# Mixture-of-experts stage of a hybrid encoder block: gate and up weights side by side, rows turned by a strided read, scatter row numbers written one block later

## The chip, the cores and the metric

The kernel runs on one core of a Trainium2 chip. The metric is the time of one execution in microseconds (us), the median of three runs. Engines are named as in the profile: PE is the matrix engine (PEld its weight loads), DVE the vector engine, ACT the scalar engine, POOL the engine that issues indirect transfers, SP the queue that issues plain transfers.

## What is computed

One encoder block: projections, stick-breaking attention, RWKV-7 time mixing, an output product, and then a mixture of experts, which is the part that this change touches. Everything is float32.

```python
D_MODEL = 1024; SEQ = 2048; N_GROUPS = 4; EXPERTS_PER_GROUP = 8   # 32 experts
TOP_K = 2; D_EXPERT = 512

def hierarchical_moe(h, w_rg, w_re, w_g, w_u, w_d):
    group_logits = hf @ w_rg                 # the best of 4 groups
    exp_logits = (hf @ w_re)                 # the best 2 of its 8 experts
    ...
    def expert_block(args):
        xb, e = args
        return (silu(xb @ w_g[e]) * (xb @ w_u[e])) @ w_d[e]
    ...
    y = sum over the two slots of a token of out[slot] * gate
```

h is the normalised row of each of the 2048 tokens; w_g and w_u are 1024 x 512 and w_d is 512 x 1024 for each expert, 2 MB each, 6 MB an expert.

## The kernel before

The kernel goes through its stages one after the other: projection and attention, time mixing, then `mix_out_and_route` (output product, second norm, router logits, ranks), `place_slots` (a table of row numbers) and `run_experts`. The last one is the stage in which most of the change lies.

**Blocks.** The rows of an expert are cut into blocks of 32 (`ROWS`). A block keeps all 128 partitions busy by cutting the 1024 features of a row into 4 quarters: a gathered tile `xg` holds 32 rows x 4 quarters on the partitions and 256 features on the free axis. DVE turns it in 32 x 32 squares (`turn_rows`, L2318) into `xT`, whose chunk k (32 columns) is the stationary operand of the products. Because of this, which feature lies on which partition of `xT` depends on how the turn reads `xg`, and the weights and the stored h2 have to be laid out to fit. In the kernel before, the turn reads `xg` in order, and h2 was written permuted by `by_quarter` in `mix_out_and_route` (four instructions of 256 columns for a tile, L1924); the router weights `w_r` are loaded in the same permuted order by 16 small transfers.

**A block on PE.** `gate_up` runs `project` twice (L2246): 32 products of 128 columns into `gate_ps` and then 32 into `up_ps`, each product in one of four 32-column strips of the array. `down` (L2260) runs 16 products of 256 columns into `y_ps`. Each appears twice in the trace, since a float32 product takes two passes. The order is software-pipelined by one block: gate_up(b), down(b-1), gate_up(b+1), down(b), and so on.

**A block on the other engines.** ACT computes silu of `gate_ps` (L2303) as soon as the gate product is done, then copies the previous block's `y_ps` into `y[j]` (`copy_y`, L2297); before it overwrites `y[j]` it waits until the scatter of two blocks before has landed (`stored[j]`). POOL gathers rows (L2207) three to four blocks ahead and scatters each finished `y[j]` into the output with an addition (`add`, L2215), for which it waits for the row numbers `put[j]` (`rows_known`) and for the copy. `take`, `put`, `y`, `xg` have two buffers each; `xT`, `h`, `hT` and every PSUM bank have one. DVE does this in one_block(b), strictly in this order:

```python
dve.tensor_copy(gate[j], ...)                 # L2326
dve.wait_ge(up_done, b + 1)
turn_rows(1 - j, i + j)                       # L2318, rows of block b+1
next_rows(1 - j, b + 3)                       # L2314
dve.wait_ge(silu_ready, b + 1)
dve.scalar_tensor_tensor(h, sil, gate[j], up_ps)   # L2332, its end releases gate_up(b+1)
dve.wait_ge(y_done, b)
dve.transpose(hT, h)                          # L2336, its end releases down(b)
number_rows(b, j, i)                          # waits for scatter(b-2), then L2323: put[j]
```

**Weights.** `ExpertWeights` keeps three slots of 6 MB (one of them in the tile `high`). When the last block of expert e is done, SP issues the refill for expert e+3: four transfers of 512 KB for gate, four for up, four for down, in this order. Gate and up go to 128 partitions, 4 KB of one partition in a piece. Each of the four down transfers goes to one quarter, 32 partitions, with four pieces of 4 KB for each. PE's code for the experts is a loop over three experts, so it jumps back once in three experts; inside, each expert has a loop over its blocks.

Of the kernel before, what the change touches and what calls it, by code (L numbers as in the profile page):

```python
# [24 lines left out]
P = 128  # L25
# [1626 lines left out]
class ExpertWeights:  # L1652


    def __init__(self, nc, ctx, program, w_g, w_u, w_d):
        sb, _, sem = makers(nc, ctx, program)
        self.dram = (w_g, w_u, w_d)
        self.wg, self.wu, self.wd = [], [], []
        for s in range(SLOTS - 1):
            self.add_slot(sb, s)  # L1660
        self.gu_loaded = [sem(f"gu_loaded{s}") for s in range(SLOTS)]
        self.d_loaded = [sem(f"d_loaded{s}") for s in range(SLOTS)]

    def add_slot(self, sb, s, home=None):
        if home is None:
            self.wg.append(sb(f"wg{s}_", [P, KT, FF]))
            self.wu.append(sb(f"wu{s}_", [P, KT, FF]))
        else:
            self.wg.append(home[:, 0:KT * FF].rearrange("p (k f) -> p k f", f=FF))
            self.wu.append(home[:, KT * FF:2 * KT * FF].rearrange("p (k f) -> p k f", f=FF))  # L1670
        self.wd.append(sb(f"wd{s}_", [P, FF // P, D]))

    def load(self, sp, turn, s, part=None):

        w_g, w_u, w_d = self.dram
        e = turn % N_GROUPS * PER_GROUP + turn // N_GROUPS
        for x, (to, src) in enumerate(((self.wg, w_g), (self.wu, w_u))):
            if part in (None, x):  # L1680
                rows = src[0, bass.ds(e, 1), :, :].rearrange("o (p k) f -> p (o k) f", p=P)
                for k in range(0, KT, 2):
                    sp.dma_start(to[s][:, k:k + 2, :], rows[:, k:k + 2, :]).then_inc(self.gu_loaded[s], 16)
        if part in (None, 2):
            rows = w_d[0, bass.ds(e, 1), :, :].rearrange("o (q k p) d -> q p (o k) d", q=4, k=FF // P)
            for q in range(4):
                sp.dma_start(self.wd[s][q * ROWS:(q + 1) * ROWS, :, :], rows[q]).then_inc(self.d_loaded[s], 16)


class MixOut:  # L1690
# [20 lines left out]
    def products(self, pe, s, half, ks):  # L1711
# [3 lines left out]
        if half == 1 and k == KT - 1:  # L1715
            done.then_inc(self.mixed, 1)


def by_quarter(row, q):


    return row[:, q * 256:(q + 1) * 256].rearrange("t (p k) -> t k p", k=KT)


def mix_out_and_route(nc, program, E_all, ranks, gates, totals, x, norm2_gain, w_rg, w_re, experts, mix, ps, x1_dram, h2_dram):


    with ExitStack() as ctx:
# [42 lines left out]
        with nc.Block() as block:  # L1771
            @block.sync
            def _(sp):
# [14 lines left out]
                mix.load_rows(sp, 3, 1)  # L1788
                for j in range(4):
                    for cols, src in ((slice(0, N_GROUPS), w_rg), (slice(N_GROUPS, NL), w_re)):  # L1790
                        rows = src[0].rearrange("(q p h j) c -> j h p q c", q=4, p=32, h=2, j=4)
                        for h in range(2):
                            sp.dma_start(w_r[32 * j:32 * j + 32, h::2, cols], rows[j, h]).then_inc(weights, 16)

# [43 lines left out]
            def _(pe):  # L1838
# [13 lines left out]
                def one_tile(t, s, n, first, last):  # L1852
# [12 lines left out]
                    if first:  # L1865
                        pe.wait_ge(weights, 256)
                    pe.wait_ge(hT_copied, CREDIT + t + 1)
# [36 lines left out]
            def _(dve):  # L1904
# [8 lines left out]
                def norm(t, s, n):  # L1913
# [8 lines left out]
                    dve.drain()  # L1922
                    for q in range(4):
                        done = dve.scalar_tensor_tensor(h2[:, s, q * 256:(q + 1) * 256].rearrange("t (k p) -> t k p", k=KT), by_quarter(x_t[:, s, :], q),  # L1924
                                                        rstd[:, :], by_quarter(gain[:, :], q), ALU.mult, ALU.mult)
                    done.then_inc(h2_ready, 1)

# [207 lines left out]
def run_experts(nc, program, n_blocks, first_block, n_pairs, from_all, to_all, gate_all, experts, h2_dram, out):  # L2135
# [8 lines left out]
    with ExitStack() as ctx:  # L2144
        sb, pb, sem = makers(nc, ctx, program)
        FT = FF // P
        QUARTERS = [slice(q * ROWS, (q + 1) * ROWS) for q in range(4)]
        wg, wu, wd = experts.wg, experts.wu, experts.wd
        gu_loaded, d_loaded = experts.gu_loaded, experts.d_loaded
# [9 lines left out]
        warm = sb("warm7", [P, 1])  # L2159
        gate_ps, up_ps, y_ps = [pb(n, [P, 512]) for n in ("gate_ps7", "up_ps7", "y_ps7")]  # L2160
        names = "rows_known h_ready gate_done up_done silu_ready hT_ready y_done y_copied".split()
        rows_known, h_ready, gate_done, up_done, silu_ready, hT_ready, y_done, y_copied = [sem(f"p7_{n}") for n in names]
        gathered = [sem(f"p7_gathered{j}") for j in range(2)]
# [26 lines left out]
        with nc.Block() as block:  # L2190
# [51 lines left out]
            def _(pe):  # L2242
                def project(to_ps, w, done):
                    for k in range(KT):
                        for q in range(4):
                            last = pe.matmul(to_ps[QUARTERS[q], 0:P], xT[:, k * ROWS:(k + 1) * ROWS], w[:, k, q * P:(q + 1) * P],  # L2246
                                             start=(k == 0), stop=(k == KT - 1))
                    last.then_inc(done, 1)

                def gate_up(b, s):  # L2250
                    pe.wait_ge(h_ready, b + 1)
                    project(gate_ps, wg[s], gate_done)
                    project(up_ps, wu[s], up_done)

                def down(b, s):
                    pe.wait_ge(hT_ready, b + 1)
                    pe.wait_ge(y_copied, b + CREDIT)
                    for k in range(FT):
                        for q in range(4):
                            last = pe.matmul(y_ps[QUARTERS[q], 0:256], hT[:, k * ROWS:(k + 1) * ROWS], wd[s][:, k, q * 256:(q + 1) * 256],  # L2260
                                             start=(k == 0), stop=(k == FT - 1))
                    last.then_inc(y_done, 1)
# [29 lines left out]
            def _(act):  # L2292
# [6 lines left out]
                def one_block(b, j, i, first):  # L2299
                    if j == 0:  # L2300
                        act.activation(warm[:, :], gate_all[:, 0:1], ACT.Silu)
                    act.wait_ge(gate_done, b + 1)
                    act.activation(sil[:, :], gate_ps[:, 0:P], ACT.Silu).then_inc(silu_ready, 1)  # L2303
                    if not first:
                        copy_y(b - 1, 1 - j, i - 1 + j)
# [6 lines left out]
            def _(dve):  # L2312
# [3 lines left out]
                def turn_rows(j, i):  # L2316
                    dve.wait_ge(gathered[j], i * 16 + 16)  # L2317
                    dve.transpose(xT[:, :], xg[j][:, :])  # L2318

# [5 lines left out]
                def one_block(b, j, i, first):  # L2325
                    dve.tensor_copy(gate[j][:, :], gate_all[:, bass.ds(b, 1)])  # L2326
                    dve.drain()
                    dve.wait_ge(up_done, b + 1)  # L2328
                    turn_rows(1 - j, i + j)
                    next_rows(1 - j, b + 3)  # L2330
                    dve.wait_ge(silu_ready, b + 1)
                    dve.scalar_tensor_tensor(h[:, :], sil[:, :], gate[j][:, :], up_ps[:, 0:P], ALU.mult, ALU.mult).then_inc(h_ready, 1)  # L2332
                    dve.drain()  # L2333
                    if not first:
                        dve.wait_ge(y_done, b)
                    dve.transpose(hT[:, :], h[:, :]).then_inc(hT_ready, 1)  # L2336
                    number_rows(b, j, i)

# [3 lines left out]
                next_rows(0, 2).then_inc(h_ready, 1)  # L2342
                pairs_of_blocks(dve, pairs_of(dve), one_block)


# [59 lines left out]
```

## Time and profile before

| | |
|---|---|
| median of 3 runs | 3112.17 us (3100.03 to 3113.31) |
| the profiled execution | 3115.87 us, span of its core 3114.1 us |
| granted PE clock, mean over the span | 0.95 |
| PE / PEld / DVE / ACT / POOL busy | 88% / 60% / 39% / 28% / 26% |
| instructions | 103696 |
| moved by transfers | 371.28 MB, mean 119 GB/s |

The shares are means over stages that differ. The stage of the experts begins at 2074 us, when SP issues the third expert's weights, and lasts to the end of the span, a third of the whole. Idle time of an engine counts only where PE waits for it, since PE is the engine that the stage keeps busiest.

### The profile page before, as it was taken

The page shows a single profiled execution, that of the slowest core. Times are in us where ns is not written, and L with a number is a line of the kernel's source. Part 1 is how long each engine was busy: PE and PEld are TensorE (multiplying, and loading weights), DVE is VectorE, ACT ScalarE, POOL GpSimd, SP SyncE. Part 2 cuts the span into 40 slices and gives each one's busy share as a digit, 9 for nine tenths or more (in the row PEclk, how much of TensorE's full clock was granted, in tenths as well). Part 3 has the DMA queues.
Part 4 walks back from the last instruction along what each step waited for, and adds up shares of the span by engine and source line. Part 5 has one row for each costly group of instructions (what it writes and reads, how often), then busy time and mean ns, then how long its engine had stood idle before and what let it go on. Part 6 is the DMA issues. An engine that isn't in the chain of part 4 may idle for free. (4 is left out here: it accounts for less than half of the span.)

```text
span 3114.1 us, 103696 instructions
## 1 busy us (share of the span) xinstructions
PE 2732.7 (88%) x45126; PEld 1866.7 (60%) x45127; DVE 1227.8 (39%) x2580; ACT 880.7 (28%) x1768; POOL 805.7 (26%) x815
## 2 busy tenths in 40 slices
PE   8999999999999996888888899948787878878778
PEld 4444444444666665777777455537666667667666
DVE  2323221115888875676666244441111111112111
ACT  1112100003666665554544234411010100101011
POOL 0000300000111005656555000024333333333334
PEclk9999999999999998999999999969898988889988
DMA  3212131113022110111120265337878887889783
GB/s 126 68 51 67 56 113 47 54 61 94 5 69 66 29 72 28 34 48 38 37 55 20 86 189 192 120 104 204 257 205 239 238 219 200 228 250 267 214 259 65
DMA packets 208684, 371.28 MB, mean 119 GB/s; under 512 B 35233, under 2 KB 135073, under 8 KB 205698
## 3 DMA queue, kind: packets, MB, share of 16 engines
q1 hardware_dynamic: 180642, 328.72, 34.1%
q0 software_dynamic: 27744, 38.03, 6.6%
q8 instruction: 255, 4.18, 0.6%
q14 instruction: 43, 0.35, 0.0%
HBM read 296.17 MB, written 70.52 MB: 118 GB/s over the span
## 5 line engine op out<-in xcount | busy, mean ns | idle before, releaser
L712 DVE TENSOR_TENSOR_SCAN h_all<-h_all 128x512 f32<-128x512 f32 (+3 forms) x320 | 345.7, 1128 | 70.0 <-ACT h_all L664 43.5
L2246 PE MATMUL gate_ps<-wg_,xT 128*32 128x128 f32 x6336 | 224.0, 300 | 138.6 <-issue 72.4
L344 PE MATMUL ps<-low,high 128*128 128x512 f32 x768 | 336.7, 595 | 2.4 <-issue 2.4
L2207 POOL DMA_INDIRECT xg<-h,take x146 | 144.6, 991 | 604.7 <-DVE h L2332 540.5
L2246 PEld LDWEIGHTS gate_ps<-wg_,xT 128*32 128x32 f32 x6336 | 198.0, 121 | 171.8 <-issue 79.7
L2260 PE MATMUL y_ps<-wd_,hT 128*32 128x256 f32 x4608 | 277.9, 380 | 4.6 <-issue 4.1
L344 PEld LDWEIGHTS ps<-low,high 128*128 128x128 f32 x768 | 144.3, 191 | 172.8 <-issue 172.8
L2215 POOL DMA_INDIRECT out<-y,put x144 | 228.8, 1589 | 63.4 <-issue 52.9
L1713 PE MATMUL ps<-high 128*128 128x512 f32 x512 | 232.5, 605 | 11.6 <-DMA high<-mixT 11.2
L690 POOL TENSOR_SCALAR_AFFINE_SELECT h_all<-h_all 128x256 f32<-128x256 f32 x64 | 39.5, 617 | 705.0 <-ACT h_all L664 704.9
L2297 ACT COPY y<-y_ps 128x256 f32<-128x256 f32 x144 | 53.7, 373 | 548.2 <-PE y_ps L2260 409.0
L2246 PE MATMUL up_ps<-wu_,xT 128*32 128x128 f32 x6336 | 202.5, 281 | 0.0
L2260 PEld LDWEIGHTS y_ps<-wd_,hT 128*32 128x32 f32 x4608 | 146.1, 110 | 81.7 <-issue 4.7
L444 PE MATMUL ps<-h_all,w_first 128*128 128x512 f32 x448 | 193.6, 592 | 0.0
L2323 DVE COPY put<-to_all 128x1 int32 (+1 forms) x144 | 20.6, 143 | 431.8 <-DMA out<-y,put 431.6
L2246 PEld LDWEIGHTS up_ps<-wu_,xT 128*32 128x32 f32 x6336 | 186.1, 115 | 1.5
L664 ACT ACTIVATE h_all<-ps 128x1024 f32<-128x1024 f32 (+3 forms) x160 | 143.6, 898 | 152.8 <-PE ps L617 152.6
L2318 DVE STREAM_TRANSPOSE xT<-xg 128x256 f32<-128x256 f32 x145 | 64.6, 446 | 294.9 <-PE up_ps L2246 270.3
L628 PEld LDWEIGHTS ps<-ident,h_all 128*128 128x128 f32 x1088 | 116.3, 141 | 107.2 <-DVE h_all L712 75.5
L1713 PEld LDWEIGHTS ps<-high 128*128 128x128 f32 x512 | 95.5, 193 | 118.7 <-issue 117.9
L444 PE MATMUL ps<-h_all,low 128*128 128x512 f32 x384 | 165.8, 592 | 0.0
L628 PE MATMUL ps<-ident,h_all 128*128 128x128 f32 x1088 | 155.1, 281 | 4.5 <-DVE h_all L712 4.1
(318 smaller groups left out, 4559.0 us busy)
## 6 DMA issues: line engine op xcount, KB each, us to landing
wd_<-in_w_exp_down SPq DMA_DIRECT2D x128, 512.0 KB
wg_<-in_w_exp_gate SPq DMA_DIRECT2D x88, 512.0 KB
wu_<-in_w_exp_up SPq DMA_DIRECT2D x88, 512.0 KB
high<-in_w_exp_gate SPq DMA_DIRECT2D x40, 512.0 KB
high<-in_w_exp_up SPq DMA_DIRECT2D x40, 512.0 KB
pT<-low SPq DMA_DIRECT2D x13, 1024.0 KB, 3.9
rkv<-pT SPq DMA_DIRECT2D x96, 128.0 KB, 2.5
high<-in_x SPq DMA_DIRECT2D x16, 512.0 KB, 4.1
```

Of the source, the lines that this page charges most:

```text
L344: done = pe.matmul(qkv_ps[:, part, :], hT[:, s, k, :], w_sb[:, k, part * SBW:(part + 1) * SBW], start=(k == 0), stop=(k == KT - 1))
L444: last = pe.matmul(p_ps[:, s, g, :], w[s][:, k, :], h_all[:, k, g * GT:(g + 1) * GT], start=(k == 0), stop=(k == KT - 1))
L628: last = pe.transpose(prodT_ps[h][:, b * P:(b + 1) * P], prod[:, n % KEPT, h, b * P:(b + 1) * P], ident[:, :])
L664: act.activation(keep[:, n % KEPT, :, 0:w], z_ps[n % 2][:, :, 0:w], ACT.Sigmoid, scale=-SCALE).then_inc(kept, 1)
L712: dve.tensor_tensor_scan(prod[:, n % KEPT, h, 0:w][:, ::-1], rows, rows, so_far, ALU.mult, ALU.bypass).then_inc(scanned, 1)
L1713: done = pe.matmul(self.ps[:, s, half, :], self.rows[:, s, k, :], self.w[:, k, half * 512:(half + 1) * 512], start=(k == 0), stop=(k == KT ...
L2207: pool.indirect_dma_start(out=xg[j][:, :], out_offset=None, in_=h2_quarters[:, :], in_offset=bass.IndirectOffsetOnAxis(ap=take[j][:, 0:1], ...
L2215: pool.indirect_dma_start(out=out_quarters[:, :], out_offset=bass.IndirectOffsetOnAxis(ap=put[j][:, 0:1], axis=0), in_=y[j][:, :], in_offs ...
L2246: last = pe.matmul(to_ps[QUARTERS[q], 0:P], xT[:, k * ROWS:(k + 1) * ROWS], w[:, k, q * P:(q + 1) * P], start=(k == 0), stop=(k == KT - 1))
L2260: last = pe.matmul(y_ps[QUARTERS[q], 0:256], hT[:, k * ROWS:(k + 1) * ROWS], wd[s][:, k, q * 256:(q + 1) * 256], start=(k == 0), stop=(k = ...
L2297: act.copy(y[j][:, :], y_ps[:, 0:256]).then_inc(y_copied, 1)
L2318: dve.transpose(xT[:, :], xg[j][:, :])
```

## The change

Five edits that belong together:

- `ExpertWeights`: one tile `gate_up[s]` holds gate and up side by side ([P, KT, 2, FF]), so that the pieces of a transfer into it are 2 KB instead of 4 KB. The down weights are loaded with partition p holding rows 4p to 4p+3, in four transfers of one k each, every one of them to all 128 partitions.
- `gate_up` on PE: one product of 256 columns (128 of gate, 128 of up) for each k and quarter instead of two of 128; one PSUM bank `gu_ps` and one semaphore `gu_done` instead of two each. ACT's silu now waits for both products.
- `turn_rows` and the turn of `h`: the same transpose, reading with a stride of 8 elements (`xg`) or 4 (`h`).
- `mix_out_and_route`: h2 is written in natural order by one instruction of 1024 columns instead of four of 256 with strided reads; the router weights come in 2 transfers instead of 16.
- DVE's `number_rows`: written for block b-1 at the end of one_block(b), and once more behind the loop.

```diff
-            self.wg.append(sb(f"wg{s}_", [P, KT, FF]))
-            self.wu.append(sb(f"wu{s}_", [P, KT, FF]))
+            self.gate_up.append(sb(f"gate_up{s}_", [P, KT, 2, FF]))
...
-                    sp.dma_start(to[s][:, k:k + 2, :], rows[:, k:k + 2, :]).then_inc(self.gu_loaded[s], 16)
+                    sp.dma_start(self.gate_up[s][:, k:k + 2, x, :], rows[:, k:k + 2, :]).then_inc(self.gu_loaded[s], 16)
...
-            rows = w_d[0, bass.ds(e, 1), :, :].rearrange("o (q k p) d -> q p (o k) d", q=4, k=FF // P)
-            for q in range(4):
-                sp.dma_start(self.wd[s][q * ROWS:(q + 1) * ROWS, :, :], rows[q]).then_inc(self.d_loaded[s], 16)
+            rows = w_d[0, bass.ds(e, 1), :, :].rearrange("o (p k) d -> p (o k) d", p=P)
+            for k in range(FF // P):
+                sp.dma_start(self.down[s][:, k, :], rows[:, k, :]).then_inc(self.d_loaded[s], 16)
...
-                for j in range(4):
-                    for cols, src in ((slice(0, N_GROUPS), w_rg), (slice(N_GROUPS, NL), w_re)):
-                        rows = src[0].rearrange("(q p h j) c -> j h p q c", q=4, p=32, h=2, j=4)
-                        for h in range(2):
-                            sp.dma_start(w_r[32 * j:32 * j + 32, h::2, cols], rows[j, h]).then_inc(weights, 16)
+                sp.dma_start(w_r[:, :, 0:N_GROUPS], w_rg[0].rearrange("(k p) c -> p k c", p=P)).then_inc(weights, 16)
+                sp.dma_start(w_r[:, :, N_GROUPS:NL], w_re[0].rearrange("(k p) c -> p k c", p=P)).then_inc(weights, 16)
...
-                    for q in range(4):
-                        done = dve.scalar_tensor_tensor(h2[:, s, q * 256:(q + 1) * 256].rearrange("t (k p) -> t k p", k=KT), by_quarter(x_t[:, s, :], q),
-                                                        rstd[:, :], by_quarter(gain[:, :], q), ALU.mult, ALU.mult)
-                    done.then_inc(h2_ready, 1)
+                    dve.scalar_tensor_tensor(h2[:, s, :], x_t[:, s, :], rstd[:, :], gain[:, :], ALU.mult, ALU.mult).then_inc(h2_ready, 1)
...
-                def project(to_ps, w, done):
-                    for k in range(KT):
-                        for q in range(4):
-                            last = pe.matmul(to_ps[QUARTERS[q], 0:P], xT[:, k * ROWS:(k + 1) * ROWS], w[:, k, q * P:(q + 1) * P],
-                                             start=(k == 0), stop=(k == KT - 1))
-                    last.then_inc(done, 1)
-
-                def gate_up(b, s):
-                    pe.wait_ge(h_ready, b + 1)
-                    project(gate_ps, wg[s], gate_done)
-                    project(up_ps, wu[s], up_done)
+                def gate_up(b, s):
+                    pe.wait_ge(h_ready, b + 1)
+                    for k in range(KT):
+                        for q in range(4):
+                            last = pe.matmul(gu_ps[QUARTERS[q], 0:2 * P].rearrange("t (x f) -> t x f", x=2), xT[:, k * ROWS:(k + 1) * ROWS],
+                                             w_gu[s][:, k, :, q * P:(q + 1) * P], start=(k == 0), stop=(k == KT - 1))
+                    last.then_inc(gu_done, 1)
...
-                    act.wait_ge(gate_done, b + 1)
-                    act.activation(sil[:, :], gate_ps[:, 0:P], ACT.Silu).then_inc(silu_ready, 1)
+                    act.wait_ge(gu_done, b + 1)
+                    act.activation(sil[:, :], gu_ps[:, 0:P], ACT.Silu).then_inc(silu_ready, 1)
...
-                    dve.transpose(xT[:, :], xg[j][:, :])
+                    dve.transpose(xT[:, :].rearrange("p (k t) -> p k t", k=KT), xg[j][:, :].rearrange("t (p k) -> t k p", k=KT))
...
-                    dve.transpose(hT[:, :], h[:, :]).then_inc(hT_ready, 1)
-                    number_rows(b, j, i)
+                    dve.transpose(hT[:, :].rearrange("p (k t) -> p k t", k=FT), h[:, :].rearrange("t (p k) -> t k p", k=FT)).then_inc(hT_ready, 1)
+                    if not first:
+                        number_rows(b - 1, 1 - j, i - 1 + j)
...
+                last = last_pair(dve)
+                number_rows(last * 2 + 1, 1, last)
```

## Rows read from the trace of the kernel before

**Rows 1.** Busy time by engine, PE clock, DMA share, GB/s, whole expert stage.
```profile
2082.00:3104.00 1022.00, 827.53 (x23040) 697.87 (x23040) 186.90 (x865) 103.70 (x359) 369.75 (x287) 0.91 0.80 221
```

**Rows 2.** Waits, 2080 us to the end: waiting line, releaser, total us, times, longest.
```profile
DVE put L2323 <- DMA out<-y,put: 431.6, 103, 9.0
...
ACT y L2297 <- DMA out<-y,put: 139.2, 24, 7.0
...
PE gate_ps L2246 <- DVE h L2332: 116.3, 47, 5.6
...
PE gate_ps L2246 <- issue: 72.4, 9, 9.3
```

**Rows 3.** Timeline of one block at full pitch: start us, duration us, engine, instructions.
```profile
2405.14 1.92 PE L2246 MATMUL gate_ps<-wg_,xT 128*32 128x128 f32 x64
...
2405.47 0.37 ACT L2297 COPY y<-y_ps 128x256 f32<-128x256 f32 x1 [3.65 <-PE y_ps L2260]
...
2407.14 0.28 ACT L2303 ACTIVATE sil<-gate_ps 128x128 f32<-128x128 f32 x1 [1.30 <-PE gate_ps L2246]
...
2408.63 1.90 PE L2260 MATMUL y_ps<-wd_,hT 128*32 128x256 f32 x32
2408.99 0.45 DVE L2318 STREAM_TRANSPOSE xT<-xg 128x256 f32<-128x256 f32 x1 [3.19 <-PE up_ps L2246]
...
2409.39 0.33 DVE L2332 SCALAR_TENSOR_TENSOR h<-sil,gate,up_ps 128x128 f32<-128x128 f32 x1
2410.14 1.87 PEld L2246 LDWEIGHTS gate_ps<-wg_,xT 128*32 128x32 f32 x64
2410.36 1.92 PE L2246 MATMUL gate_ps<-wg_,xT 128*32 128x128 f32 x64
```

**Rows 4.** Timeline: two scatters and the waits for them, during a refill.
```profile
2406.68 1.59 POOL L2215 DMA_INDIRECT out<-y,put  x1 [0.39 <-issue]
...
2414.97 0.16 DVE L2323 COPY put<-to_all 128x1 int32 x1 [4.05 <-DMA out<-y,put]
```
```profile
2418.72 1.59 POOL L2215 DMA_INDIRECT out<-y,put  x1 [0.30 <-issue]
...
2429.51 0.15 DVE L2323 COPY put<-to_all 128x1 int32 x1 [7.02 <-DMA out<-y,put]
...
2431.22 3.64 PE L2246 MATMUL gate_ps<-high,xT 128*32 128x128 f32 x64 [3.89 <-DVE h L2332]
```

**Rows 5.** SP's last issues of a refill; windows of 1 us (last figures: DMA share, GB/s).
```profile
2078.13 2.11 SPq L1687 DMA_DIRECT2D wd_<-in_w_exp_down  x4
```
```profile
22.00:23.00 1.00, 1.00 (x4) 0.52 (x3) 0.00 (x0) 0.00 (x0) 0.00 (x0) 1.00 1.04 385
2083.00:2084.00 1.00, 1.00 (x24) 0.93 (x20) 0.00 (x0) 0.00 (x0) 0.25 (x1) 0.50 1.04 418
2091.00:2092.00 1.00, 1.00 (x48) 1.00 (x42) 0.00 (x0) 0.28 (x1) 0.00 (x0) 1.00 1.04 209
```

**Rows 6.** Timeline: a refill's first issue, and two waits of PE named issue.
```profile
2372.26 2.18 SPq L1683 DMA_DIRECT2D high<-in_w_exp_gate  x4
```
```profile
2397.84 2.58 PE L2246 MATMUL gate_ps<-wg_,xT 128*32 128x128 f32 x44 [8.91 <-issue]
```
```profile
2706.88 3.19 PEld L2246 LDWEIGHTS gate_ps<-wg_,xT 128*32 128x32 f32 x64 [4.23 <-issue]
```

**Rows 7.** DVE groups by form: count, busy us, mean ns, idle before.
```profile
L2318 DVE STREAM_TRANSPOSE xT<-xg 128x256 f32<-128x256 f32 x145 | 64.6, 446 | 294.9 <-PE up_ps L2246 270.3 <-issue 17.4 <-DMA xg<-h,take 7.2
...
L2336 DVE STREAM_TRANSPOSE hT<-h 128x128 f32<-128x128 f32 x144 | 44.9, 312 | 88.4 <-PE y_ps L2260 83.5
...
L1924 DVE SCALAR_TENSOR_TENSOR h_t<-x_t,rstd,gain 128x256 f32<-128x256 f32 x64 | 39.3, 676 | 1.2
...
L1251 DVE SCALAR_TENSOR_TENSOR yn<-yn,vecs,bonus 128x256 f32<-128x256 f32 x32 | 18.9, 630 | 1.4
...
L1917 DVE TENSOR_TENSOR x_t<-x_t,ps 128x1024 f32<-128x1024 f32 x16 | 19.5, 1221 | 9.5 <-DMA x_t<-in_x 7.5 <-issue 1.9
```

More of the change, by code:

```diff
@@ L1657, in __init__ @@
         self.dram = (w_g, w_u, w_d)
-        self.wg, self.wu, self.wd = [], [], []
+        self.gate_up, self.down = [], []
         for s in range(SLOTS - 1):
@@ L1665, in add_slot @@
         if home is None:
-            self.wg.append(sb(f"wg{s}_", [P, KT, FF]))
-            self.wu.append(sb(f"wu{s}_", [P, KT, FF]))
-        else:
-            self.wg.append(home[:, 0:KT * FF].rearrange("p (k f) -> p k f", f=FF))
-            self.wu.append(home[:, KT * FF:2 * KT * FF].rearrange("p (k f) -> p k f", f=FF))
-        self.wd.append(sb(f"wd{s}_", [P, FF // P, D]))
+            self.gate_up.append(sb(f"gate_up{s}_", [P, KT, 2, FF]))
+        else:
+            self.gate_up.append(home[:, 0:2 * KT * FF].rearrange("p (k x f) -> p k x f", x=2, f=FF))
+        self.down.append(sb(f"down{s}_", [P, FF // P, D]))
     def load(self, sp, turn, s, part=None):
@@ L1678, in load @@
         e = turn % N_GROUPS * PER_GROUP + turn // N_GROUPS
-        for x, (to, src) in enumerate(((self.wg, w_g), (self.wu, w_u))):
+        for x, src in enumerate((w_g, w_u)):
             if part in (None, x):
@@ L1716, in products @@
             done.then_inc(self.mixed, 1)
-def by_quarter(row, q):
-    return row[:, q * 256:(q + 1) * 256].rearrange("t (p k) -> t k p", k=KT)
 def mix_out_and_route(nc, program, E_all, ranks, gates, totals, x, norm2_gain, w_rg, w_re, experts, mix, ps, x1_dram, h2_dram):
@@ L1865, in one_tile @@
                     if first:
-                        pe.wait_ge(weights, 256)
+                        pe.wait_ge(weights, 32)
                     pe.wait_ge(hT_copied, CREDIT + t + 1)
@@ L2147, in run_experts @@
         QUARTERS = [slice(q * ROWS, (q + 1) * ROWS) for q in range(4)]
-        wg, wu, wd = experts.wg, experts.wu, experts.wd
+        w_gu, w_d = experts.gate_up, experts.down
         gu_loaded, d_loaded = experts.gu_loaded, experts.d_loaded
@@ L2159, in run_experts @@
         warm = sb("warm7", [P, 1])
-        gate_ps, up_ps, y_ps = [pb(n, [P, 512]) for n in ("gate_ps7", "up_ps7", "y_ps7")]
-        names = "rows_known h_ready gate_done up_done silu_ready hT_ready y_done y_copied".split()
-        rows_known, h_ready, gate_done, up_done, silu_ready, hT_ready, y_done, y_copied = [sem(f"p7_{n}") for n in names]
+        gu_ps, y_ps = [pb(n, [P, 512]) for n in ("gu_ps7", "y_ps7")]
+        names = "rows_known h_ready gu_done silu_ready hT_ready y_done y_copied".split()
+        rows_known, h_ready, gu_done, silu_ready, hT_ready, y_done, y_copied = [sem(f"p7_{n}") for n in names]
         gathered = [sem(f"p7_gathered{j}") for j in range(2)]
@@ L2259, in down @@
                         for q in range(4):
-                            last = pe.matmul(y_ps[QUARTERS[q], 0:256], hT[:, k * ROWS:(k + 1) * ROWS], wd[s][:, k, q * 256:(q + 1) * 256],
+                            last = pe.matmul(y_ps[QUARTERS[q], 0:256], hT[:, k * ROWS:(k + 1) * ROWS], w_d[s][:, k, q * 256:(q + 1) * 256],
                                              start=(k == 0), stop=(k == FT - 1))
@@ L2327, in one_block @@
                     dve.drain()
-                    dve.wait_ge(up_done, b + 1)
+                    dve.wait_ge(gu_done, b + 1)
                     turn_rows(1 - j, i + j)
@@ L2331, in one_block @@
                     dve.wait_ge(silu_ready, b + 1)
-                    dve.scalar_tensor_tensor(h[:, :], sil[:, :], gate[j][:, :], up_ps[:, 0:P], ALU.mult, ALU.mult).then_inc(h_ready, 1)
+                    dve.scalar_tensor_tensor(h[:, :], sil[:, :], gate[j][:, :], gu_ps[:, P:2 * P], ALU.mult, ALU.mult).then_inc(h_ready, 1)
                     dve.drain()
```

## Prediction

> **What bounds the kernel now.** I read the windows of the expert stage first, then the waits in it, then one block on the timeline, then the transfers. In the window of the stage [rows 1] the reader is to see three figures: 1022 us long, PE busy 827.5 of them, granted clock 0.91. One block at full pitch [rows 3] is 2405.14 to 2410.36, 5.22 us, gapless on PE: gate and up 3.49, down 1.73. There are 144 blocks (one turn each, and one ahead [rows 7]), so the products alone need 144 x 5.22 = 752 us. The stage thus loses 1022 - 827.5 = 194 us to an idle PE and 827.5 - 752 = 76 us to products at the lower clock (1.2 instead of 2.4 GHz) after such idle times.
>
> The waits [rows 2] split the 194: 116 us for DVE's h, 72 us in nine waits named "issue"; of the 5 or 6 left over I count 4 as a tenth of these, 76 in all. The first has a cause one step further back: DVE sat 431.6 us, 103 times, before writing `put`, waiting for a scatter. On the timeline [rows 4] the scatter issued at 2406.68 releases `put` at 2414.97, 8.3 us later, and the one at 2418.72 at 2429.51, 10.8 us later; the next gate product starts at 2431.22 after 3.89 us of idle and takes 3.64 instead of 1.92 us at the low clock.
>
> How long may a scatter take before it costs? The copy of y starts at 2405.47 and its scatter is issued at 2406.68, 1.2 us on [rows 3, 4]. `put` of two blocks later is written after the next block's copy, and from a late `put` to PE's next load are 1.71 us (2429.51 to 2431.22). At full pitch that load starts at 2410.14, 4.67 us after the copy. So 5.22 + 4.67 - 1.71 - 1.2 = 7.0 us. Both scatters shown take more.
>
> The refill itself has two speeds [rows 5]. While gate and up stream into 128 partitions the queues move 418 GB/s; while the four down transfers, each to 32 partitions, are under way, 209 GB/s with the engines just as busy (share 1.04). 4.2 MB at the one and 2.1 MB at the other are 10 + 10 us. The longest scatters lie in the second half: the longest wait of `put` is 9.0 us [rows 2] and the wait starts about 3.8 us after the issue (2429.51 - 7.02 - 2418.72), so up to 12.8 us.
>
> **Part by part.**
>
> *Row numbers one block later.* `put(b-1)` is written behind hT(b), when y of b-1 is just being copied, so POOL gets both at once and loses nothing. The scatter that `put` waits for is one block older, so the limit goes from 7.0 to 12.2 us, past nearly all of the range 8.3 to 12.8. What is late next: ACT's copy, which waits for the same scatter for its y buffer (139 us, 24 times [rows 2]). It has to be done before the next down product, which starts 3.16 us after a punctual copy; less the copy itself that leaves 2.7. So a single scatter may take 10.44 + 2.7 - 1.2 = 11.9 us, and all of them in a row 10.44 - 1.2 = 9.2. Queued behind that copy on ACT is only the next silu.
>
> *Down weights to 128 partitions.* The transfer takes the shape that gate and up have now (4 KB pieces, 128 partitions), so I price it at their 418 GB/s: 5 us instead of 10 per refill, and the scatters in it go from 10.8 to about the 8.3 of the first half, under 9.2. With both edits the 116 us of PE's waits go; I leave 12 for single late scatters: -104.
>
> *Clock.* PE drops to 1.2 GHz after idle times. Those that stay are the start and the ten waits named issue (below); one costs 6.4 - 3.5 = 2.9 us (the gate loads at 2706.88 take 3.19, and up as much again), 11 x 2.9 = 32. With 2 for what is left of the scatter waits, 34 of the 76 stay: -42.
>
> *The waits named issue.* They come once in three experts, where PE's code jumps back, and are none of the change's subject. I read them as instruction loads that queue with the refill: the one at 2397.84 began 16.7 us after its refill's first issue and ended 25.6 us after it, when the refill was through; with no refill under way it is 4.2 us [rows 6]. After the change the refills end some 5 us earlier, but PE also reaches the jump earlier. An expert with four blocks is still in the refill at the jump, one with five or more is not: I take 3 of 9 down to 4.2: -10. Ends: 0, and -34 if all go to 4.2. The gate and up code is half as many instructions; if that spares the load, all 76 and their clock go.
>
> *One product for gate and up.* A 256-column pair runs at the pitch of the down products: 2 x 1.73 = 3.46 against 3.49, so 0.03 x 144: -4. Halving the weight loads is worth nothing, since they lie under the products. Silu starts now when both are done; it takes 0.28 us and runs beside the turn of 0.45 [rows 3], which DVE has to do first: 0. If the turn were ahead of time, silu would cost its 0.28.
>
> *2 KB pieces.* The first weights of the kernel come in pieces of 2 KB at 385 GB/s [rows 5], 8% under the 418; that is 0.9 us of a refill, hidden: 0.
>
> *Strided turns.* The trace has no strided transpose. A turn costs 134 ns for 128 more elements (446 - 312) [rows 7], about 1.05 ns each. The nearest row is the h2 instruction, which reads both inputs at this very stride of 8: 676 ns, against 630 for one of the same shape read in order. So the low end is 0.05 us, and a second cycle for each of the 256 elements, 0.27, is what I take at worst as usual; both are under PE's slack, for h ends at 2409.72 and PE's next load starts at 2410.14 [rows 3], 0.42 less a hand-over that I put at 0.06, so 0.36: 0. hT's turn is wanted only after a whole gate and up, 3.49 us. Beyond the slack each 0.1 us costs 14 us. The Trainium skill ("SBUF — State Buffer", section "Door 1: The DMA port swizzle") says that SBUF is read in lines of 16 bytes, and that accesses which move to a new line each time pay a penalty; it gives no size. By that rule every element of these turns pays, since the stride is 32 bytes; the h2 row, with its 46 ns, hardly agrees.
>
> *Router and h2.* One instruction of 1024 columns should take what the addition of that size takes, 1.22 us, to 1.35, in place of four at 39.3 / 64 = 0.61 (2.46) [rows 7]. PE has a queue of output products in front of it for all tiles but the last: -1. The router weights were there before the first logits: fewer issues on SP only let the expert weights start earlier: 0.
>
> Sum: -104 - 42 - 10 - 4 - 1 = -161 on 3115.9 of the profiled execution, 2955. That execution lies 3.7 over the median of the runs, so 2951; I say 2950.
>
> **Rivals.**
>
> A, the sum above. For it: the waits are regular and their cause is in the trace twice.
>
> B, the waits for instructions shrink with the code. All at 4.2 us gives -24 more, all gone with their clock -66 and -27. Between 2925 and 2857, say 2885. Against it: the wait without traffic is 4.2 us, which looks like latency and not size.
>
> C, strided turns cost more than the slack. At four cycles for an element the turn takes 0.45 + 0.8 us, 0.44 over the slack, +63 us: 3015. Against it: the h2 row. The rule of the Trainium skill's page "SBUF — State Buffer" on lines of 16 bytes would make this the outcome if its penalty were that large.
>
> D, the wait moves on instead of going: the 2 KB pieces run at only the 209 GB/s of the down transfers now, a refill is 20 + 5 us and more with the scatters' share, as long as an expert of 4.5 blocks (23.5 us). Scatters stay at 11 to 12 us, over the 9.2 that ACT's copy allows in a row. Half of the gain goes: 3040. Against it: the 385 GB/s.
>
> E, slower than before. The same strided turn, now at 2.1 us or more (0.45 + 0.36 + 180 / 144 = 2.06 is where gain and loss cancel by 0.5%), which is eight cycles for an element. At nine, 2.6 us, the kernel takes 3190. Nothing in the rows is near that.
>
> F, no change: the stage is held by something that both kernels share, such as the total traffic. Against it: 1022 us at 221 GB/s [rows 1] are 226 MB, which at 385 GB/s need 590 us, well under 752.
>
> **How the numbers follow.** A 0.60, B 0.12, C 0.12, D 0.09, E 0.04, F 0.03. The likeliest is A, 2950, its own range 2915 to 2990. For 8 in 10 I go down into B (2870) and up through C (3025), which leaves out D, E, F and a part of B. About 0.5%, 16 us, is what a measurement of this kernel can tell from none: faster 0.92 (A to D, less a little), same 0.03, slower 0.05.
>
> **What would show it.** Right: DVE's wait before `put` falls from 431 us to under 60; a scatter issued late in a refill lands in 8 to 9 us; PE's wait for h under 25 us; no window of a refill near 209 GB/s; gate-up-down at 5.19 us; PE busy in the stage near 780; the waits named issue about 60 to 70 us and now the largest loss. Wrong: a turn over 0.8 us and PE waiting for h by the same small amount in every block (C, E); ACT's y waiting for scatters in most blocks (D); waits named issue gone (B). What would make the number wrong most easily is the price of the instruction loads, which no row shows under the new traffic.

## The result, and the profile after

| | before | after |
|---|---|---|
| median of 8 runs each | 3109.34 us (3096.54 to 3113.43) | 2845.37 us (2842.35 to 2848.51) |
| the profiled execution | 3115.87 us | 2849.61 us |
| ratio | | 0.9159, 95% interval 0.9142 to 0.9175 |

The change takes 264 us off. The prediction said 2950 with a range of 2870 to 3025: the direction was right and the time lies 25 us below the range.

The window of the expert stage of the changed kernel answers to [rows 1]. Its columns are the same: busy time by engine, then granted PE clock, DMA share and GB/s.

```profile
2080.00:2840.00 760.00, 751.12 (x13800) 461.77 (x13792) 217.82 (x863) 103.86 (x359) 370.28 (x287) 1.00 0.90 294
```

PE is busy for 751 of 760 us, at full clock; before it was 827.5 of 1022 at 0.91. The transfers move about the same bytes (223 and 226 MB) at 294 GB/s instead of 221. The waits of the stage, which answer to [rows 2]:

```profile
PE gu_ps L2234 <- DVE take L2297: 11.2, 1, 11.2
...
DVE xT L2301 <- DMA xg<-h,take: 7.3, 1, 7.3
...
PE gu_ps L2234 <- issue: 3.7, 9, 0.4
...
PE gu_ps L2234 <- DVE h L2315: 1.1, 1, 1.1
```

DVE's 431.6 us before `put` and ACT's 139.2 us before the copy are no longer in the list at all, PE's 116.3 us for h are 1.1 and its 72.4 us named issue are 3.7. What is left is the start of the stage, the first two lines. One block on the timeline, which answers to [rows 3]:

```profile
2602.46 1.92 PE L2243 MATMUL y_ps<-down_,hT 128*32 128x256 f32 x32
2602.71 0.28 ACT L2286 ACTIVATE sil<-gu_ps 128x128 f32<-128x128 f32 x1 [3.63 <-PE gu_ps L2234]
2602.82 0.66 DVE L2301 STREAM_TRANSPOSE xT<-xg 128x256 f32<-128x256 f32 x1 [3.69 <-PE gu_ps L2234]
...
2603.43 0.34 DVE L2315 SCALAR_TENSOR_TENSOR h<-sil,gate,gu_ps 128x128 f32<-128x128 f32 x1
...
2604.19 3.64 PE L2234 MATMUL gu_ps<-gate_up_,xT 128*32 128x256 f32 x64
...
2604.80 0.10 DVE L2306 COPY put<-to_all 128x1 int32 x1
...
2605.90 1.59 POOL L2202 DMA_INDIRECT out<-y,put  x1 [0.33 <-issue]
...
2607.64 1.92 PE L2243 MATMUL y_ps<-down_,hT 128*32 128x256 f32 x32
```

Down to down is 5.18 us (2602.46 to 2607.64), against 5.22. Silu and the slower turn (0.66 instead of 0.45 us) both lie beside the down product, and `put` is written 0.6 us after the next gate and up product has begun, 1.1 us ahead of the scatter. In a 1 us window of the second half of a refill, where [rows 5] showed 209 GB/s, the queues now move 416. In the first half, where the pieces are now 2 KB, a window shows 411:

```profile
2242.00:2243.00 1.00, 1.00 (x24) 0.64 (x20) 0.51 (x3) 0.37 (x1) 0.88 (x1) 1.00 1.06 416
2235.00:2236.00 1.00, 1.00 (x27) 0.62 (x20) 0.80 (x3) 0.28 (x1) 0.00 (x0) 1.00 1.07 411
```

The second window does hold the small pieces: in it the queue of the weights moved 0.41 MB in 215 packets, 1.9 KB each.

```profile
q1 hardware_dynamic: 215, 0.41, 106.1%
```

The queue that loads instructions is the view that the prediction did not look at. Its rows give packets, MB and share. In the expert stage of the kernel before (2082 to 3104 us):

```profile
q8 instruction: 94, 1.54, 0.6%
```

and of the changed kernel (2080 to 2840 us):

```profile
q8 instruction: 8, 0.13, 0.1%
```

### The profile page after: what moved, and what is told of

Read it like the earlier page. It is cut to its first block and busy times, and to the rows that moved or that the text cites. A ratio compares the mean times of both kernels' runs of the same rounds, so it can differ in the third digit from the quotient of the medians.

```text
span 2847.8 us, 85196 instructions
## 1 busy us (share of the span) xinstructions
PE 2659.2 (93%) x35910; PEld 1632.1 (57%) x35911; DVE 1240.4 (44%) x2532; ACT 880.8 (31%) x1768; POOL 806.3 (28%) x815
## 5 line engine op out<-in xcount | busy, mean ns | idle before, releaser
L2234 PE MATMUL gu_ps<-gate_up_,xT 128*32 128x256 f32 x6336 | 363.8, 382 | 16.4 <-DVE take L2297 11.2
L2234 PEld LDWEIGHTS gu_ps<-gate_up_,xT 128*32 128x32 f32 x6336 | 211.8, 111 | 153.8 <-issue 17.2
L2301 DVE STREAM_TRANSPOSE xT<-xg 128x256 f32<-128x256 f32 x145 | 95.7, 660 | 447.1 <-PE gu_ps L2234 439.8
L2243 PE MATMUL y_ps<-down_,hT 128*32 128x256 f32 x4608 | 275.7, 379 | 0.6 <-ACT y L2280 0.6
L2243 PEld LDWEIGHTS y_ps<-down_,hT 128*32 128x32 f32 x4608 | 155.2, 110 | 94.2 <-ACT y L2280 1.1
L2286 ACT ACTIVATE sil<-gu_ps 128x128 f32<-128x128 f32 x144 | 40.0, 278 | 442.2 <-PE gu_ps L2234 442.2
L2234 PE MATMUL gu_ps<-high,xT 128*32 128x256 f32 x2880 | 164.0, 379 | 0.0
L493 DVE TENSOR_TENSOR low<-low 128x2048 f32<-128x2048 f32 x13 | 29.8, 2292 | 292.9 <-ACT low L470 292.9
L670 ACT COPY h_all<-ps 128x512 f32<-128x512 f32 (+3 forms) x320 | 151.0, 526 | 6.9 <-PE ps L628 6.3
```

The lines of the kernel that those rows point to most:

```text
L670: act.copy(prodT[:, n % 2, h, 0:w], prodT_ps[h][:, 0:w]).then_inc(turned_copied, 1)
L2234: last = pe.matmul(gu_ps[QUARTERS[q], 0:2 * P].rearrange("t (x f) -> t x f", x=2), xT[:, k * ROWS:(k + 1) * ROWS], w_gu[s][:, k, :, q * P: ...
L2301: dve.transpose(xT[:, :].rearrange("p (k t) -> p k t", k=KT), xg[j][:, :].rearrange("t (p k) -> t k p", k=KT))
```

## Experiments

Each kernel's median stands beside one of the kernel before that was measured with it on the same chip (3103.0, 3104.0 or 3100.9 us). The stage before the experts ends at times that differ by up to 13 us between the profiled executions, with no order by kernel, so I also give the length of the expert stage in the profiled execution, from DVE's first copy into `take` to the end of the span: 1040.0 us before, 778.8 after.

### One edit put back: two products again

```diff
-                            last = pe.matmul(gu_ps[QUARTERS[q], 0:2 * P] ..., w_gu[s][:, k, :, q * P:(q + 1) * P], ...)
+                    for x in range(2):
...
+                                last = pe.matmul(gu_ps[QUARTERS[q], x * P:(x + 1) * P], ..., w_gu[s][:, k, x, q * P:(q + 1) * P], ...)
```

> The changed kernel with gate and up as two products of 128 columns again (the same tile, bank and semaphore), so that PE's code for a block grows from 48 products back to 80. Code theory (the waits named issue went because the loop over three experts got short enough to stay on the chip): instruction loads in the expert stage return from 8 to about 90, PE's waits named issue return to 60 to 80 us with 25 to 30 us of low clock behind them, and the time is 2930 to 2950. Traffic theory (they went because the refills are over sooner): the waits stay near 4 us and the time is 2850 to 2855, the 4 us of the longer pitch more.

2932.1 us (2926.3 to 2938.3), ratio to before 0.9436 (0.9395 to 0.9478), stage 871.7 us. The waits in it, issue rows of PE only:

```profile
PE gu_ps L2235 <- issue: 55.7, 17, 6.4
...
PE y_ps L2244 <- issue: 11.9, 6, 2.3
```

There were 93 instruction loads in the stage instead of 8. The stage is 93 us longer: 64 are these waits (67.6 less the 3.7 that the changed kernel has too), and 29 are longer products (PE busy 783.2 us in the whole stage instead of 753.9), by the low clock behind the waits and, for up to 6 of them, by the pitch. The code theory stands, the traffic theory falls: the refills are loaded by the same transfers as in the changed kernel, at over 400 GB/s in either half, and the waits are back. Nine of them, 4.0 to 6.4 us and 51 us together, lie where PE's loop jumps back; the other fourteen are at most 2.3 us.

### The single product alone, on the kernel before

With the product goes what it needs: gate and up side by side in one tile (so 2 KB pieces), and one bank and one semaphore.

```diff
-                    project(gate_ps, wg[s], gate_done)
-                    project(up_ps, wu[s], up_done)
+                            last = pe.matmul(gu_ps[...], xT[...], w_gu[s][:, k, :, q * P:(q + 1) * P], ...)
```

> The kernel before with the one product for gate and up alone; down weights, row numbers and turns as before. Code theory: instruction loads in the stage fall from 94 to about 8, the 76 us named issue go, and with the low clock behind them the time falls by 60 to 110 us, to 3000 to 3050; DVE's wait before put stays at 400 us or more. Traffic theory: 3100 to 3110, nothing but the 4 us of the pitch.

2998.7 us (2995.3 to 3002.8), ratio 0.9661 (0.962 to 0.9703), stage 929.9 us. Waits of the stage:

```profile
DVE put L2317 <- DMA out<-y,put: 401.2, 112, 8.4
PE gu_ps L2245 <- DVE h L2326: 109.3, 51, 5.0
...
PE gu_ps L2245 <- issue: 1.2, 3, 0.4
```

The scatter waits stay, the waits named issue go with the instruction loads (7 in the stage). This edit, priced at 4 us in the prediction, is worth 104 us by itself. Of the 110 us of the stage, 75 are the waits named issue, 28 are products at the low clock and at the longer pitch (PE busy 799.6 instead of 827.5), 7 are waits for h.

### Row numbers one block later alone, on the kernel before

```diff
-                    number_rows(b, j, i)
+                    if not first:
+                        number_rows(b - 1, 1 - j, i - 1 + j)
```

> The kernel before with the row numbers written one block later alone. Mechanism of the prediction: the limit for a scatter goes from 7.0 to about 12.2 us, PE's waits for h fall from 116 to under 25 us, and the time to about 2975 (2960 to 3000), with the waits named issue still at 60 to 80 us. Rival: the wait moves on to ACT's copy of y, and less than half of the 116 us goes, 3050 or more.

3022.8 us (3017.9 to 3030.4), ratio 0.9739 (0.9694 to 0.9784), stage 954.1 us.

```profile
ACT y L2297 <- DMA out<-y,put: 171.2, 38, 6.8
PE gate_ps L2246 <- issue: 101.7, 21, 9.0
DVE put L2323 <- DMA out<-y,put: 45.7, 35, 3.4
...
PE y_ps L2260 <- issue: 27.8, 11, 4.6
...
PE gate_ps L2246 <- DVE h L2332: 0.9, 1, 0.9
```

PE's waits for h went as the limit said (116 to 0.9 us), and ACT's wait costs PE 1.6 us, so the rival falls too. But the gain was 80 and not 130: the waits named issue grew from 76 to 130 us. The long ones at the loop's jump did not grow: nine of them, 74 us together, against 72 before. What is new are 22 short ones of 1.3 to 3.4 us further into the loop, nearly all in the second block of its second expert, whose weights lie in `high`, and in the down product behind it. In the kernel before, PE waited at this same place for h, in nine of the loop's ten turns, 3.6 to 5.6 us each. One turn, in the kernel before and in this one:

```profile
2208.72 3.64 PE L2246 MATMUL gate_ps<-wg_,xT 128*32 128x128 f32 x64 [9.17 <-issue]
...
2244.46 3.64 PE L2246 MATMUL gate_ps<-high,xT 128*32 128x128 f32 x64 [5.64 <-DVE h L2332]
```
```profile
2190.50 3.64 PE L2246 MATMUL gate_ps<-wg_,xT 128*32 128x128 f32 x64 [8.21 <-issue]
...
2222.05 2.81 PE L2246 MATMUL gate_ps<-high,xT 128*32 128x128 f32 x59 [2.64 <-issue]
```

So the wait for a scatter had hidden a shorter wait for code behind it. That the code was on its way during the longer wait is the likely reading; no row of the kernel before shows it apart.

### Down weights to 128 partitions alone, on the kernel before

```diff
-            for q in range(4):
-                sp.dma_start(self.wd[s][q * ROWS:(q + 1) * ROWS, :, :], rows[q]).then_inc(self.d_loaded[s], 16)
+            for k in range(FF // P):
+                sp.dma_start(self.wd[s][:, k, :], rows[:, k, :]).then_inc(self.d_loaded[s], 16)
...
-                    dve.transpose(hT[:, :], h[:, :]).then_inc(hT_ready, 1)
+                    dve.transpose(hT[:, :].rearrange("p (k t) -> p k t", k=FT), h[:, :].rearrange("t (p k) -> t k p", k=FT)).then_inc(hT_ready, 1)
```

> The kernel before with the down weights in transfers to 128 partitions alone (and the turn of h that this needs). Mechanism of the prediction: no window of a refill near 209 GB/s, scatters of the second half in 8 to 9 us instead of 10.8 and more, still over the limit of 7.0; each costs PE 1 to 2 us instead of 4. PE's waits for h about 50 us, time 3010 to 3050. Traffic theory: on top of it the waits named issue fall from 76 to under 45 us and the time is under 3010.

2968.0 us (2965.4 to 2968.5), ratio 0.9555 (0.9515 to 0.9596), stage 901.6 us: the strongest of the three edits alone. The time is that of the traffic theory (under 3010), but its condition, waits named issue under 45 us, is not met.

```profile
DVE put L2323 <- DMA out<-y,put: 310.8, 101, 5.1
PE gate_ps L2246 <- issue: 48.4, 12, 6.5
PE gate_ps L2246 <- DVE h L2332: 36.1, 41, 2.1
PE y_ps L2260 <- issue: 8.1, 6, 2.0
```

DVE still waits before `put` 101 times, but never longer than 5.1 us (9.0 before), and PE's share of it falls from 116 to 36 us. The waits named issue fall from 76 to 57 us, with as many instruction loads as before (255 in the span). The rest of the 138 us of the stage is the clock: PE is busy 788.8 us instead of 827.5, 39 less. So the traffic sets how long such a wait is (up to 9.3 us behind the 32-partition transfers, 6.5 behind the others; the nine at the jump 48 us instead of 72), and the code decides whether there is one.

### The row numbers put back in the changed kernel

```diff
-                    if not first:
-                        number_rows(b - 1, 1 - j, i - 1 + j)
+                    number_rows(b, j, i)
```

> The changed kernel with the row numbers written in their old place, everything else as changed. If each edit alone were needed for its part, 60 us and more would come back. The limit theory says: scatters in 8 to 9 us against a limit of 7.0 less the 0.2 us of the slower turn, so 1 to 2 us for each of about four scatters of 29 refills, some hidden, PE's waits for h 30 to 50 us: 2875 to 2900. No waits named issue.

2890.9 us (2889.5 to 2894.4), ratio 0.9306 (0.9276 to 0.9337), stage 824.5 us, as expected. Two scatters of a refill and the waits that they end:

```profile
2407.82 1.59 POOL L2202 DMA_INDIRECT out<-y,put  x1 [0.31 <-issue]
2412.67 1.59 POOL L2202 DMA_INDIRECT out<-y,put  x1 [0.30 <-issue]
2416.31 0.15 DVE L2306 COPY put<-to_all 128x1 int32 x1 [4.64 <-DMA out<-y,put]
...
2418.10 3.66 PE L2234 MATMUL gu_ps<-gate_up_,xT 128*32 128x256 f32 x64 [1.75 <-DVE h L2315]
2420.01 0.15 DVE L2306 COPY put<-to_all 128x1 int32 x1 [1.45 <-DMA out<-y,put]
```

8.5 and 7.3 us from issue to release, over the limit of 7.0 and far from the 10.8 of [rows 4]. The first costs PE 1.75 us; 8.5 - 7.0 and the 0.2 of the slower turn give 1.7. No wait of PE follows the second, as I read it because the block is already late by the first and its `put` is wanted later. In the stage PE waits 40.7 us for h in 55 waits of at most 1.9 us, and the granted clock stays at 1.00 (PE busy 757.0 of 800 us).

### The down weights put back in the changed kernel

The diff is that of the experiment above, the other way round.

> The changed kernel with the down weights in transfers to 32 partitions as before. Limit theory: scatters of the second half of a refill take 11 to 12.8 us again, against 12.2 for the row numbers and 9.2 in a row for ACT's copy of y; ACT waits for scatters 100 us and more, PE only where two follow each other, 10 to 30 us with the low clock: 2855 to 2885. Rival: a refill of 20 us and more with the scatters' share is now as long as an expert at full pitch, PE waits for weights too, and the time is over 2920.

2971.1 us (2955.8 to 2981.2), ratio 0.9556 (0.9508 to 0.9603), stage 909.3 us. The rival holds.

```profile
ACT y L2280 <- DMA out<-y,put: 219.7, 64, 5.7
DVE xT L2301 <- DMA xg<-h,take: 123.2, 38, 7.3
DVE put L2306 <- DMA out<-y,put: 87.1, 56, 4.1
PE gu_ps L2234 <- DMA down_<-in_w_exp_down: 61.0, 15, 10.2
PE gu_ps L2234 <- DVE h L2315: 24.9, 21, 2.6
```

The window of its stage shows why:

```profile
2080.00:2960.00 880.00, 779.61 (x13716) 451.00 (x13708) 212.67 (x858) 102.51 (x357) 367.07 (x285) 0.96 0.98 251
```

The queues are busy for 98% of the stage at 251 GB/s. Each refill follows the one before without a gap (SP begins one at 2311.05 and the next at 2339.32, 28 us for an expert of 23 us of products), so PE waits for weights (61.0 us) and, a new thing, DVE for gathered rows. With PE's other waits gone, the queues bound the stage when the down weights go to 32 partitions; with 128 they do not.

### A second turn

```diff
+                    for to in (spareT, xT):
+                        dve.transpose(to[:, :]..., xg[j][:, :]...)
```

This kernel does one transpose more for each block, whose result nothing reads.

> The changed kernel with a second turn of each gathered tile, into a tile that nothing reads, ahead of the real one. It measures how much room DVE's turn has. If the room of 0.36 us in the kernel before is right, the slower turn has used 0.2 and about 0.15 is left; a second turn adds 0.6, so 0.4 to 0.5 us for each of 144 blocks: 2900 to 2915, pitch 5.6 to 5.7. If DVE has more room than that, under 2870.

2874.3 us (2868.5 to 2876.4), ratio 0.9246 (0.9215 to 0.9278), stage 805.6 us. Expected was 2900 to 2915. 0.58 us more on DVE cost 0.19 us for each block (26.8 / 144), so the changed kernel has 0.39 us of room left, and the kernel before had 0.6, not 0.36. The timeline of the changed kernel says the same: h ends at 2603.77 and the product begins at 2604.19, 0.42 us later, of which some 0.05 is the hand-over. I had measured the room to PE's weight load (2410.14), which runs ahead of the product, but it is the product (2410.36 [rows 3]) that counts: where h comes late, load and product begin together, both at 2405.07 in this kernel, 0.05 us after h. By the same correction the limit for a scatter is 7.2 and not 7.0 us, which would put the price of the 8.5 us scatter above at 1.5 instead of 1.7; the 1.75 measured does not decide between them.

### How long may PE's loop be?

In the changed kernel, gate and up as two products only in some of the six bodies of the loop over three experts:

```diff
-                        gate_up(start + n, s)
+                        gate_up_apart(start + n, s)      # three loop bodies: 384 products in the loop
...
-                    gate_up(start, s)
+                    (gate_up_apart if x < 1 else gate_up)(start, s)      # and one first block: 416; x < 2: 448
```

> The changed kernel with gate and up as two products only in the bodies of the loops over an expert's blocks, not in its first block: 384 products in PE's loop over three experts, between 288 (changed) and 480 (split). If the code stays on the chip whole or not at all, the instruction loads are either 8 in the stage and the time 2850, or in proportion to the size (some 75) and the time 2910 to 2935. If only what does not fit is loaded again, something between, 30 to 50 loads.

> As split_loops, and one of the three first blocks in PE's loop over three experts with two products as well: 416 products in the loop, between 384 (no instruction loads beyond the first) and 480 (loads in every turn). If the code is kept or loaded as a whole: 2850 with about 170 instruction loads in the span, or over 2900 with about 235.

> The same with two of the three first blocks: 448 products. As for 416; together they halve the gap between 384 and 480 twice. At least one of the two is expected to be over the size, with some 245 instruction loads and 2905 to 2930.

The instruction queue over the whole span, with 384 products and with 416:

```profile
q8 instruction: 172, 2.82, 0.4%
```
```profile
q8 instruction: 253, 4.15, 0.6%
```

| products in the loop | kernel | us | stage, us | instruction loads, whole span |
|---|---|---|---|---|
| 288 | changed | 2845.4 | 778.8 | 169 |
| 384 | split_loops | 2850.5 (2842.1 to 2853.6) | 781.6 | 172 |
| 416 | split_416, one run | 2922.2 | 857.5 | 253 |
| 448 | split_448, one run | 2924.2 | 857.8 | 253 |
| 480 | split | 2932.1 | 871.7 | 255 |

It is all or nothing. 96 products more cost 3 us of stage, the next 32 cost 76, and after that the number of loads hardly grows. (416 and 448 were run once each; a gap of over 70 us is far over the 25 us by which the runs of one kernel differ at most here.) By the trace a product is four instructions (two loads, two products), so the edge lies between 1536 and 1664 of them, not counting the waits and register instructions in the loop.

The page "Runtime: NRT & Kernel Launch" of the Trainium skill (section "Instruction fetch mechanics") says that PE has an instruction memory of 128 KiB, or 2048 instructions, that it is refilled in blocks of 16 KiB, and that a taken branch whose target lies outside a window of two such blocks costs a fetch stall. The rows agree on the blocks, 255 loads are 4.18 MB, 16.4 KB each, and on the stall, since the longest waits lie at the loop's jump back. They do not agree on the window: with 384 products the loop jumps back over at least 1536 instructions, an estimated six blocks by the page's 256 instructions to a block, and the whole span has only 3 loads more than with 288. How many instructions the loop has besides its products, and so whether the edge is the page's 2048, no run here shows.

### Turns in order again, in the changed kernel

```diff
-                    dve.transpose(xT[:, :].rearrange("p (k t) -> p k t", k=KT), xg[j][:, :].rearrange("t (p k) -> t k p", k=KT))
+                    dve.transpose(xT[:, :], xg[j][:, :])
```

with h2 and the router weights as before.

> The changed kernel with the gathered rows turned in order again, and with it h2 written permuted in four pieces and the router weights in 16 transfers, as before. The strided turn takes 0.66 us and the one in order 0.45; if both lie inside DVE's room, nothing comes of it in the expert stage, and the h2 part costs about 1 us: 2843 to 2852. If the stride cost time, the kernel would now be faster, under 2835.

2846.8 us (2844.2 to 2851.9), ratio 0.9171 (0.914 to 0.9201), stage 776.4 us against 778.8. No difference that can be measured: the strided turn is free here, and so is what it replaces.

### Gathers ahead of the third expert's weights

```diff
+                for j in range(2):
+                    sp.wait_ge(gathered[j], 16)
                 experts.load(sp, SLOTS - 1, SLOTS - 1)
```

> The changed kernel with the third expert's weights asked for only when the first two gathered tiles have landed. In the changed kernel the first turn waits 7.3 us for its gather, which shares the queues with 6 MB of weights; a scatter without traffic lands in about 4 us. If that share is the cause, the stage starts 3 to 5 us earlier: 2840 to 2843. If the gather is slow by itself, 2845 to 2848.

2839.5 us (2836.8 to 2847.3), ratio 0.9154 (0.9121 to 0.9188), stage 773.9 us. The wait for the first gather:

```profile
DVE xT L2303 <- DMA xg<-h,take: 3.5, 1, 3.5
```

3.5 us instead of 7.3, and a stage 4.9 us shorter, in one profiled execution each. The median is 7 us under that of the kernel with the turns in order, which was measured beside it, and 6 under the changed kernel's, which was not; the intervals overlap, so that it beats the changed kernel is likely but not shown.

## Why the prediction was wrong

**The terms of the sum**, on the profiled executions (-266; predicted -161):

| term | predicted | measured |
|---|---|---|
| PE waiting for h behind scatters | -104 | 116.3 to 1.1: -115 |
| waits named issue | -10 | 76 to 3.7: -73 |
| low clock | -42 | 76 to about 8 (PE busy 753.9 less 144 x 5.18): -68 |
| pitch of a block | -4 | 5.22 to 5.18: -6 |
| ahead of the expert stage | -1 | -5, within what the start of the stage differs between executions |

**The step that failed** is the sentence that the waits named issue "are none of the change's subject", and with it the 10 us at which their loss stands in the sum. They were its subject, and 73 us of them went: the single product for gate and up takes PE's loop from 480 to 288 products, and at 384 and below (between 384 and 416 lies the edge) the loop's code is no longer loaded again in each turn. The prediction had read the waits rightly as instruction loads and had this outcome as rival B at 0.12, "all gone with their clock", but argued that 4.2 us without traffic "looks like latency and not size". Both are true: each wait is a latency, and size decides whether it exists. The view that would have told was the instruction queue, 94 loads in ten turns of a loop, which means the same code again in every turn. The kernel with two products in the loop, at 2932 us, is what the prediction foresaw with 2950: its waits named issue are 67.6 us, where the prediction left 66, and its low clock is about 31 (783.2 - 752), where it left 34.

**The clock** follows from this: nearly all of the remaining low-clock time had been booked behind waits that no longer exist. Without the failed step and its clock, 63 and 26 us, the sum is 16 us off, 11 of them the single late scatters that the prediction allowed for and that did not come.

**What held.** The limit of 7.0 us for a scatter agrees, within some 0.2 us, with the one that took 8.5 us and cost 1.75. That the later row numbers lift it over nearly all scatters is shown by the 0.9 us of PE's waits for h with this edit alone; where the new limit lies was not measured. The down transfers ran at double rate. 2 KB pieces run nearly as fast as 4 KB ones (411 against 418 GB/s); I had allowed 8% less. Silu is hidden. C and E fall: the strided turn takes 0.66 us instead of 0.45, 0.21 more, where my guess at worst was 0.27:

```profile
L2301 DVE STREAM_TRANSPOSE xT<-xg 128x256 f32<-128x256 f32 x145 | 95.7, 660 | 447.1 <-PE gu_ps L2234 439.8 <-DMA xg<-h,take 7.3
```

This row agrees with the rule of the Trainium skill on lines of 16 bytes ("SBUF — State Buffer", section "Door 1: The DMA port swizzle") after all, with a penalty of 0.21 us for 256 elements; the h2 row, which spoke against it, had told nothing of a transpose. That the lines are the cause no run here isolates. D falls with the 411 GB/s, but its mechanism is real: it is what happens when the down transfers stay slow (2971 us). F falls with the 264 us. Two figures of rival E were off, without weight for the forecast: by its own prices a turn of 2.6 us comes to 3208 us and not 3190, and 2.1 us are seven cycles for an element and not eight.

**The parts do not add.** With the medians of the eight kernels that have or lack each of the three edits:

| | rows early | rows late |
|---|---|---|
| two products, down to 32 partitions | 3103 (before) | 3023 |
| two products, down to 128 | 2968 | 2932 (with strided xT) |
| one product, down to 32 | 2999 | 2971 (with strided xT) |
| one product, down to 128 (with strided xT) | 2891 | 2845 (changed) |

The later row numbers are worth 80 us alone, and 36, 28 and 46 beside other edits, since waits for scatters, for code and for weights can fall on the same place: take one away and PE meets the next, as the two turns shown for the later row numbers alone have it. For the weights this is argued and not shown row by row.

## What to carry to other kernels

Before a wait of PE that ends by "issue" is set aside, look at the instruction queue: if its loads come in every turn of a loop, the size of the loop's code is a cost, and making it shorter (here from 480 to 288 products, and 384 was enough) can remove the waits altogether. Look at the rate of each kind of transfer in windows of 1 us: a transfer to 32 partitions that runs at half the rate holds up everything that shares the queues. And where several waits can fall on the same place, price what is left when each alone is gone, not only the one that the list names.

## What the runs showed that was not expected

- PE's loop over three experts: 384 products in it, 172 instruction loads in the span; 416 products, 253 loads and 76 us more.
- One wait for such a load: up to 9.3 us behind transfers to 32 partitions, up to 6.5 behind transfers to 128.
- A wait for a scatter can hide a wait for code: with the first gone, the second shows at the same place in the loop, 1.3 to 3.4 us instead of 3.6 to 5.6.
- PE waits of up to 1.9 us, 55 of them in 800 us, left the granted clock at 1.00.
- A transpose of 128x256 float32 in squares of 32 takes 446 ns read in order and 660 ns read at a stride of 8 elements.
